# Segment arguments of a chunked scan: scaled copies on ScalarE in place of broadcast products on VectorE

## What was changed

VectorE's four segment arguments of a step go; ScalarE makes each of them as six activations (Copy of the 128x128 mask with a scale per partition), 24 a step. It makes the first two of the first step ahead of the scan, and then, after the exponentials of group g, the arguments two groups on, across the step's end for the last two groups. TensorE waits for ScalarE in place of VectorE.

```diff
                     def segments(g):
-                        pe.wait_ge(dve_done, when("seg_in", s, g))
+                        pe.wait_ge(act_done, when("seg_in", s, g))
...
+            def seg_args(s, g):
+
+                d, _, b = SCAN[s]
+                a = d * SSD_HEADS + g * HPG
+                for e in range(HPG):
+                    nc.scalar.activation(seg_in[:, g % 2, e * P:(e + 1) * P], const(("upto", "from")[d]), ACT.Copy,
+                        scale=la[:, b, a + e:a + e + 1]).then_inc(act_done, did.up(("seg_in", s, g)))
+
+            act.wait_ge(dve_done, when("la"))
+            for g in range(2):
+                seg_args(2 * CB, g)
...
+                        if g < 2:
+                            seg_args(s, g + 2)
+                        elif s + 1 < len(SCAN):
+                            seg_args(s + 1, g - 2)
...
-                    def seg_arg(g):
-                        if g >= 2:
-                            dve.wait_ge(pe_done, when("full", "seg", s, g - 2, 1))
-                        a = d * SSD_HEADS + g * HPG
-                        dve.wait_ge(dve_done, did.n)
-                        nc.vector.tensor_tensor(seg_in[:, g % 2, :].rearrange("p (h t) -> p h t", t=P), la[:, blk,
-                            a:a + HPG].unsqueeze(2).to_broadcast([P, HPG, P]), mask.unsqueeze(1).to_broadcast([P,
-                            HPG, P]), ALU.mult).then_inc(dve_done, did.up(("seg_in", s, g)))
...
-                    seg_arg(0)
-                    seg_arg(1)
...
                     decayed(0)
-                    seg_arg(2)
                     scaled_carry(0)
                     scaled_carry(1)
                     decayed(1)
-                    seg_arg(3)
```

## What the kernel has to compute

```python
def segsum(a):
    t = a.shape[-1]
    cs = jnp.cumsum(a, axis=-1)
    diff = cs[..., :, None] - cs[..., None, :]
    return jnp.where(np.tril(np.ones((t, t), dtype=bool)), diff, -jnp.inf)
...
    lmat = jnp.exp(segsum(a))
    cb = jnp.einsum("bclgn,bcsgn->bcgls", cm, bm)
    y_diag = jnp.einsum("bcgls,bcgels,bcsgep->bclgep", cb, lmat, xs)
    decay_states = jnp.exp(a_cs[..., -1:] - a_cs)
    states = jnp.einsum("bclgn,bcgel,bclgep->bcgepn", bm, decay_states, xs)
```

## Baseline

| | before |
|---|---|
| median of 3 runs | 3439.85 us |
| span of the profiled execution | 3436.6 us |
| 1923 to 1948 us (25 us, about one step): PE busy | 24.43 us |
| same stretch: DVE busy | 22.64 us |
| same stretch: ACT busy | 4.53 us |
| same stretch: granted PE clock | 1.00 |
| segment argument on DVE (L2376), 128x768, 32 times | 958 ns each |
| exponentials on ACT (L1686), 128x384, 64 times | 491 ns each |

### Its profile

One profiled execution on the slowest core, in us unless ns is written; L12 is line 12 of the kernel. 1 busy time (PEld: TensorE's weight loads), 2 busy tenths in 40 slices (PEclk: granted clock), 3 DMA queues, 4 the chain that ended last, 5 costly groups with the idle time before them and its releaser, 6 DMA issues.

```text
span 3436.6 us, 43500 instructions
## 1 busy us (share of the span) xinstructions
PE 3276.2 (95%) x13510; PEld 2317.5 (67%) x13510; DVE 2461.9 (72%) x2995; ACT 1660.2 (48%) x2238; POOL 482.4 (14%) x625
## 2 busy tenths in 40 slices
PE   8989999999988999989999999799999999999997
PEld 3453677774453777755645657687888888888885
DVE  4874655453964746454548984699999999999996
ACT  3332433232341423232221133588878878788884
POOL 0000000000000000000000000234433343343340
PEclk9989999999989999999999999899999999999999
DMA  5101334321101343321110022599999999999995
GB/s 199 62 31 43 108 120 140 117 92 60 51 25 49 129 140 115 117 98 46 50 61 13 25 80 86 197 356 358 373 367 356 371 373 358 365 373 367 362 370 194
DMA packets 168014, 618.37 MB, mean 180 GB/s; under 512 B 18528, under 2 KB 18656, under 8 KB 167328
## 3 DMA queue, kind: packets, MB, share of 16 engines
q1 hardware_dynamic: 157232, 573.90, 46.1%
q0 software_dynamic: 10672, 43.00, 4.4%
HBM read 587.99 MB, written 28.84 MB: 179 GB/s over the span
## 4 chain that ended last, share of the span: by engine, by line
PE 79%; DVE 13%; issue 3%; ACT 2%; DMA 2%; POOL 0%; DVEq 0%; ACTq 0%; POOLq 0%; SPq 0%
PE bank L599 52%; PE bank L1235 24%; DVE w_part L2662 3%; DMA sb_ring<-in_w 2%; DVE sb_work L1922 1%; DVE sb_rstd L1884 1%; PE bank L1225 1%; PE bank L1186 1%; PE bank L1243 1%; DVE sb_work L2070 0%; DVE sb_work L2428 0%; DVE sb_work L2384 0%; ACT w_part L1784 0%; DVE sb_work L2695 0%; PE bank L961 0%
## 5 line engine op out<-in xcount | busy, mean ns | idle before, releaser
L2662 DVE TENSOR_TENSOR w_part<-sb_ring,w_part 128x1024 fp32r<-128x1024 f32 x762 | 889.1, 1225 | 64.1 <-ACT w_part L1784 63.5
L1784 ACT ACTIVATE w_part<-sb_ring 128x1024 fp32r<-128x1024 f32 x762 | 780.5, 1055 | 150.5 <-DMA sb_ring<-in_w 80.4
L1235 PE MATMUL bank<-w_part,xg_hi 128*128 128x512 f32 x2048 | 564.0, 397 | 0.0
L599 PE MATMUL bank<-h_hi,split_part 128*128 128x512 f32 x1408 | 444.4, 400 | 7.9 <-ACT h_hi L1515 7.9
L1235 PEld LDWEIGHTS bank<-w_part,xg_hi 128*128 128x128 f32 x2048 | 383.0, 188 | 89.2
L1235 PE MATMUL bank<-w_part,xg_lo 128*128 128x512 f32 x1024 | 321.0, 395 | 0.0
L599 PEld LDWEIGHTS bank<-h_hi,split_part 128*128 128x128 f32 x1408 | 265.7, 190 | 80.5 <-issue 15.6
L1235 PE MATMUL bank<-w_part,act_hi 128*128 128x512 f32 x1024 | 284.8, 400 | 1.7 <-DVE act_lo L2705 0.9
L599 PE MATMUL bank<-sb_hT,sb_ring 128*128 128x512 f32 x576 | 261.9, 612 | 11.7 <-ACT sb_hT L1336 11.7
L599 PE MATMUL bank<-h_lo,split_part 128*128 128x512 f32 x704 | 272.3, 394 | 0.0
L599 PE MATMUL bank<-act_hi_ff,split_part 128*128 128x512 f32 x704 | 229.1, 407 | 5.7 <-DVE act_lo_ff L2243 5.7
(11 more groups left out here) (364 smaller groups left out, 4692.7 us busy)
## 6 DMA issues: line engine op xcount, KB each, us to landing
sb_ring<-in_w SPq DMA_DIRECT2D x768, 512.0 KB, 7.7
sb_ring<-in_wstream SPq DMA_DIRECT2D x304, 512.0 KB, 3.6
y_rows<-sb_padc POOLq DMA_DIRECT2D x1, 4096.0 KB, 17.3
sb_xT<-in_x SPq DMA_DIRECT2D x4, 512.0 KB, 7.3
x_rows<-sb_padc SPq DMA_DIRECT2D x1, 2048.0 KB, 10.0
residual<-sb_hT POOLq DMA_DIRECT2D x1, 2048.0 KB, 6.5
sb_hT<-residual POOLq DMA_DIRECT2D x1, 2048.0 KB, 8.0
x_rows<-sb_work SPq DMA_DIRECT2D x1, 2048.0 KB, 6.6
```

The costliest lines, as they stand in the source:

```text
L599: ins = nc.tensor.matmul(out, l, r, start=start, stop=stop)
L1235: ins = nc.tensor.matmul(out[n][:], l[:, k, :], r[:, n * 512:(n + 1) * 512], start=False, stop=(k, p) == (KD - 1, 2))
L1784: nc.scalar.activation(w_hi[t % SPLITS], ring[:, t % RING, :], ACT.Copy).then_inc(s_hi, 1)
L2662: nc.vector.tensor_tensor(w_lo[t % SPLITS], ring[:, t % RING, :], w_hi[t % SPLITS].bitcast(F32), ALU.subtract).then_inc(s_lo, 1)
```

## Forecast, written ahead of the run

The prediction had waits running through nearly full TensorE and VectorE, with the end of ScalarE's last exponentials deciding. These ending 0.1 to 0.2 us later in seven steps gave about +1 us: 3441 us, between 3434 and 3450 us.

## On the chip

The edit hardly moved the run time (+0.19%).

| | before | after |
|---|---|---|
| median | 3439.54 us (15 runs) | 3445.60 us (15 runs) |
| lowest to highest | 3438.17 to 3445.55 us | 3440.84 to 3451.14 us |
| ratio after / before, 95% interval | | 1.0019 [1.0012, 1.0026] |
| span of the profiled execution | 3436.6 us | 3442.4 us |
| from the first step's `xw` to the eighth's | 174.23 us | 182.76 us |

The kernel became 0.19% slower, about 6 us. (The last two rows are differences between the starts of the eight `xw` products, L2428 before and L2431 after.) The steps were all alike before; now five intervals of seven are about 1.7 us longer than the others of their kind.

The account below looks back on a forecast made before the run.

Parts of the forecast that it names:

- the sum: Scan's output steps: last exponentials end 0.1 to 0.2 us later in seven steps, about +1 us, giving 3441 us.
- the rivals: ScalarE copies 0.20 us apart: 4 us gained in all; copies without overlap, 0.42 us apart: 3451 us.
- The size of the copies: ScalarE, between two groups' exponentials: six copies take 5 x 0.30 + 0.40 - 0.10 = 1.8 us.
- The delay: ScalarE at each step's end: last exponentials end at about 1887.6, 0.1 to 0.2 us later, in seven steps.
- What VectorE gave up: VectorE loses four products a step; the freed time becomes idle, since its last decay product waits for ScalarE.
- about +1 us: Whole scan: total of last exponentials ending 0.1 to 0.2 us later in each of seven output steps.
- The strongest way to a slower end: ScalarE copies 0.42 us apart without overlap, last exponentials 1.5 us late in seven steps: 3451 us; slower by over 0.2%: 0.19.

Follow-up runs that it names:

- first try: Kernel before plus six unread, waited ScalarE copies ahead of the last exponentials, behind a wait for TensorE's group 1 products: 3459.39 us beside 3441.56 us, ratio 1.0055.

## Afterwards

### Why the prediction was right on the copies and wrong on what they cost

The forecast was 3441 us, about 1 us more than before, between 3434 and 3450 us, with 0.73 for a change within 0.2%. Measured were 3445.60 us beside 3439.54 us, 6 us or 0.19% more. That this lies inside the range is luck as far as the mechanism goes: what made most of the 6 us stood neither in the sum nor among the rivals.

**The main cause.** The change made TensorE wait in one piece of 0.89 us near the end of seven of the scan's eight output steps, and in five of these seven its granted clock then fell from 1.00 (2.4 GHz) to 0.50 (1.2 GHz) for about 3.3 us, at a cost of 1.69 us each: five times that is 8.4 of the 8.5 us by which the scan grew. What shows it as the cause: with ScalarE's copies untouched and that wait filled by 0.86 us of repeated matmuls, the clock was 1.00 through the scan, the steps took 25.0 us, and the kernel 3441.3 us beside 3441.6 us of the kernel before; and in the kernel before, with VectorE still making the arguments, six copies that nobody reads, put on ScalarE ahead of the last exponentials, brought a wait of 1.41 us, the half clock in seven steps of seven, and 3457.5 us beside 3440.2 us.

**The size of the copies: right.** The prediction put the six copies (masks scaled by a head's log_a) that stand between two groups' exponentials on ScalarE at 1.8 us, from an activation of 401 ns and an overlap of 0.10 us. They took 1.85 us, at 389 ns a copy.

**The delay: right.** It said that the last exponentials end 0.1 to 0.2 us later in seven steps. Without the half clock, an interval takes 25.00 us against 24.89 us: 0.11 us, and six such make 0.7 us. The last step has no copies for a successor: 24.4 us (26.08 us with the half clock in it), a gain of 0.5 us that the sum left out. Direct effects alone thus nearly cancel: about +0.2 us in the scan, where the forecast was about +1 us.

**What VectorE gave up: half told.** The prediction said that the freed time becomes idle time on VectorE. That holds (its last decay product waits 1.31 us for ScalarE). But it also let TensorE run on through the middle of the step without its small waits (1.34 us instead of 1.64 us from group 3's segment products, those that the last exponentials are taken of, to group 2's within-products behind them), come 0.62 us earlier to the last within-products, and wait there for all of it at once. The prediction followed when the last decay product would come; how long TensorE would stand still for it was not asked. This is the step that failed: "about +1 us" was the sum of delays on the path, at an unchanged TensorE clock, and the clock was the larger term by far (8.4 us in the scan).

**The strongest way to a slower end: wrong mechanism.** It was that the copies do not overlap. They do (0.29 us from start to start), and the time still rose.

**Why 6 and not 8.5 us.** The scan ended 8.86 us later, but the first expert product started only 6.7 us later (2211.4 against 2204.7 us). Behind the scan, the output products began at half clock for a shorter while (0.69 mean in the 6 us around their start, 0.50 before), which gave back 1.1 us, and 28 small products of the expert choice took 3.48 us where they had taken 4.93 us; 16 products between them took 6.13 us instead of 5.53 us. Together this gives back about 2 us. Why the clock differs there was not tried.

The Trainium skill (TensorE: Matmul & The Clock Gate, A second HAM failure mode: psum-queue depth-cycling) tells of a kernel in which frequent short idle times of TensorE between groups of matmuls make its clock go back and forth. The traces agree in kind: waits of 0.89 us once a step, and 0.50 behind five of seven of them.

**What stays open.** Why the same wait of 0.89 us costs the clock in five steps and not in the other two; both traces of the changed kernel have the same pattern. Length alone does not decide it: ahead of a context step's state products TensorE waits 2.55 us in every trace, and these ran at half clock in three of the seven traces and at full clock in the other four, those of the kernel before and of the changed kernel among them. And moving the next step's copies behind the last exponentials made steps of 24.4 us, 0.5 us shorter than before, yet the kernel took 3440.2 us beside 3441.6 us, which the interval [0.9990, 1.0009] does not tell from no change. In its trace the gain of the output steps (0.5 us in each of seven intervals, 3.5 us) is spent on two half-clock pieces, one at the end of an output step (1.69 us) and one in the context's part (1.69 us): the eighth step's `xw` started at 2012.81 us, and at 2012.93 us in the kernel before.

### What to carry to other kernels

When work moves to an engine whose results TensorE waits for, add up not only how late they come but where TensorE's waits end up: shortening the middle of a step can gather small harmless waits into one that costs the clock for microseconds after it. Work for the next step belongs behind the last result that this step waits for, not ahead of it: here that shortened the wait from 0.89 to 0.29 us and a step from 25.0 to 24.4 us. A difference of a few microseconds in equal steps, some slow and some not, is to be looked up in the granted clock by stretch before an engine's order is blamed.

### What the runs showed of the hardware that was not expected

- With waits of up to 1.42 us the loss comes in full pieces: the state products of a step end take either 2.85 us, at a clock of 1.00, or 4.45 to 4.54 us, 1.6 to 1.7 us more, at 0.50. With waits of 2.16 us (unread copies in the kernel before, first try) the clock fell in some steps before the state products began, and the loss was 1.2 to 2.9 us.
- At this place in the step, the longer the wait ahead of the last within-products, the more often the clock fell behind it: 0.17 to 0.26 us, in none of eight step ends (kernel before); 0.29 us, in one of eight (next step's copies moved back); 0.89 us, in five of seven (changed kernel); 1.41 us, in seven of seven (unread copies in the kernel before). In each of them TensorE did 1.55 us of products behind that wait and then stood still for another 0.24 us.
- TensorE was made to do 8 more passes in each of seven steps, and the kernel took 3441.3 us where it took 3445.6 and 3446.0 us without them (the kernel before, beside each: 3441.6, 3439.5 and 3440.2 us).
